# First weights ahead of x, their low parts on VectorE, and a new order for two norms and the modulation rows

## The chip, the cores and the metric

One Trainium2 chip, one core, one launch. The metric is the device time of the execution in microseconds. In the core five engines run their own instruction queues in order and wait for each other by semaphores: TensorE (matmul; PE in the profile, its weight loads PEld), VectorE (DVE), ScalarE (ACT), GpSimd (POOL) and SyncE (SP, which here only issues loads and stores). ScalarE issues some loads too.

## The reference, cut to what matters

The program is a two-layer transformer block followed by a hybrid layer, on 512 tokens of width 1024. The change touches what happens before the first attention-like mixer can start:

```python
# layer 0 of the first block
h = rms_norm(x, mix_norm_g[0])                   # x: 512 x 1024
z = h @ hg_w_in[0]                               # q, f (slots 0 to 5), i, memory query, g
# keys and values of the memory, layers 0 and 1
kv = rms_norm(mem, mem_norm_g[layer]) @ w_mem_kv[layer]      # mem: 256 x 1024
# modulation of the second block, used much later
mod_l = silu(c) @ w_ada + b_ada                  # 1024 -> 3072
mod_c = silu(c_ctx) @ w_ada + b_ada
```

Everything after that (the mixer, the output projection, two convolution networks, the latent attention, the hybrid layer) is the same before and after.

## The kernel before

**Matmuls in three parts.** Every float32 operand is split into a high part (rounded to the fast 4-byte matmul format) and a low part (the rest); a product is high x high + high x low + low x high (`three`, L385; `first_slot`, L403 to L405). Weights come in slots of 128 x 2048 (1 MB) through a pair of buffers (`wraw`, `whi`, `wlo`). For each slot s: SyncE loads `wraw` as soon as the low part of slot s-2 is done; ScalarE makes `whi` (`conv`, L1215), for s of 2 and more only after TensorE has finished slot s-2; GpSimd makes `wlo` (L1099) with a subtraction; TensorE then waits for `lo_ready`, s+1, and for the bank that VectorE empties (`emptied`), and runs 48 matmuls of 512 columns. The order on every engine is written out by hand.

**The start.** SyncE loads two quarters of x, the weights of slot 0, two quarters of x, the weights of slot 1. TensorE transposes x by chunks of 128 columns (L477; eight chunks over two banks). For each chunk VectorE copies it out (L1728) and makes its low part (`lo_x`, L1723), ScalarE makes the high part (`hi_x`, L1229) and the squares (L1238), VectorE adds the squares up (`add_sq`). x is used before its norm is known: the first slot runs on unnormed x, and `take_z0` (L1762) multiplies the result by the norm's factor `rstdn` as it empties the bank. Right behind slot 0 TensorE sums the squares over the partitions (`norm_sum`, L483 and L485), and transposes the memory (L546).

**Slots 0 to 5** are the query and the forget projections. Between them TensorE works off the twelve modulation slots (`ada_slot`, L465): each takes 1 MB of `w_ada` from three buffers, and ScalarE issues these loads (`load_ada`, L1203) at fixed places of its own queue. After slot 1 TensorE sums the memory's squares (L553), and ScalarE makes the factor (`rnorm(1)`); behind this in ScalarE's queue stand the loads 5 and 6, used after slot 2.

**The modulation rows** (`arow`, two rows in each of four groups of 32 partitions) are turned after slot 5 by 24 matmuls of two columns with a selection matrix (L570), which also add the four groups up.

**Slots 6 to 9** are the memory's keys and values (`mem_proj`): the memory, normed, is split by VectorE (L1791, L1686) and ScalarE (L1225, `hi`), eight chunks for each layer, and the slots of a layer wait for all eight (`split_done`). VectorE empties the bank of slot 6 into `km0` and that of slot 7 into `vm0`; slot 8 waits for the first, slot 9 for the second.

Of the kernel before, what the change touches and what calls it, by code (L numbers as in the profile page):

```python
# [19 lines left out]
AX = mybir.AxisListType.X  # L20
# [43 lines left out]
for _name, _c in VEC:  # L64
# [4 lines left out]

CON = [("ones", 128), ("ident", 128), ("inv", 1), ("e1", 1), ("e64", 1), ("e192", 1), ("sel", 2), ("qks", 1), ("qke", 1), ("b64", 128), ("rot", 128), ("causal", 128), ("winmask", 128),  # L70
       ("lvl", 448)]
# [26 lines left out]
def build(nc, dr, out):  # L98
# [120 lines left out]
    with ExitStack() as ctx:  # L219
        def sem(name):  # L220
            return ctx.enter_context(nc.semaphore(name))
# [23 lines left out]
        cs_zero = sem("cs_zero")  # L245
        ada_used, ada_cs, ada_row, ada_t, mod_ready = (sem(n) for n in ("ada_used", "ada_cs", "ada_row", "ada_t", "mod_ready"))
        bm_ready, ctx_used = sem("bm_ready"), sem("ctx_used")
# [77 lines left out]
        def _(sp):  # L325
            def load_x(q):
                sp.dma_start(xtok[:, :, 256 * q:256 * q + 256],
                             dr["x"].rearrange("a (t p) d -> p (a t) d", p=P)[:, :, 256 * q:256 * q + 256]).then_inc(x_in[q], 16)
# [19 lines left out]

            load_x(0)
            load_x(1)  # L350
            load(0, dr["w0"][0])
            load_x(2)
            load_x(3)
            load(1, dr["w0"][1])
# [22 lines left out]
        def _(pe):  # L377
# [101 lines left out]

            def norm_sum(n):  # L480

                pe.wait_ge(sq_added, 8 * n + 7)
                mm(ps[:, 7, :], cc("ones"), sqacc, start=True, stop=False)  # L483
                pe.wait_ge(sq_ready, 8 * n + 8)
                mm(ps[:, 7, :], cc("ones"), tb[1], start=False, stop=True).then_inc(sum_ready, 1)  # L485

# [46 lines left out]
            def mid_slot(s):  # L533
                if s > 1:
                    pe.wait_ge(emptied, s - 1)
                pe.wait_ge(lo_ready, s + 1)
                plain(s % 2).then_inc(used, 1)

            first_slot(S_Z0, 0, nx_lo)
            norm_sum(0)  # L540
            pe.wait_ge(m_in, 16)
            for n in range(4):
                pe.wait_ge(ev, 8 + n - 1)
                for j in range(4):
                    k, mt = 2 * n + j // 2, j % 2
                    last = nc.tensor.transpose(ps[:, 4 + n % 2, j * P:(j + 1) * P], mtok[:, mt, k * P:(k + 1) * P], cc("ident"))  # L546
                last.then_inc(tr, 1)
            pe.wait_ge(ada_cs, 1)
            for a in range(2):
                ada_slot(a)  # L550
            mid_slot(1)
            pe.wait_ge(msq_added, 8)
            mm(ps[:, 4, 0:NMEM], cc("ones"), msq[:, 2, :], start=True, stop=True).then_inc(sum_ready, 1)  # L553
            for a in range(2, 4):
                ada_slot(a)
            mid_slot(2)
            for a in range(4, 7):
# [7 lines left out]
            mid_slot(5)  # L565
            for tt in range(4):
                nc.tensor.transpose(ps[:, 5, 48 + tt:49 + tt], rstdn[0:1, tt * P:(tt + 1) * P], cc("ident")[0:1, 0:1])
            pe.wait_ge(ada_row, 6)
            for n in range(24):
                last = mm(ps[:, 5, 2 * n:2 * n + 2], arow[:, n // 2, n % 2 * P:n % 2 * P + P], cc("sel"), start=True, stop=True)  # L570
            last.then_inc(ada_t, 1)

# [521 lines left out]
        def _(pool):  # L1094
# [17 lines left out]
            nc.gpsimd.memset(cspad[:], 0.0).then_inc(cs_zero, 1)  # L1112
            lo_many(0, S_M + 4)
            for s in range(S_Z0B, S_Z0B + 5):
# [77 lines left out]
        def _(act):  # L1192
# [58 lines left out]
            def x_chunk(k):  # L1251
                act.wait_ge(ev, k + 1)
                hi_x("mix0", k)
            squares(0, x_chunk, range(4))
            conv_upto(0)
            act.dma_start(con[:, NC0:NC], dr["con"][:, NC0:NC]).then_inc(k_in, 16)
            act.dma_start(mtok[:], dr["mem"].rearrange("a (t p) d -> p (a t) d", p=P)).then_inc(m_in, 16)
            for a in range(3):
                load_ada(a)
            squares(0, x_chunk, range(4, 8))  # L1260
            act.wait_ge(k_in, 16)
            conv_upto(1)
            rnorm(0, ps[:, 7, :], rstdn[:], 1.0 / D, cc("e1"))
            conv_upto(2)
            for n in range(8):
                act.wait_ge(ev, 8 + n // 2 + 1)
                if n >= 2:
                    act.wait_ge(msq_added, n - 1)
                A(msq[:, n % 2, :], memT[:, n, :], ACT.Square).then_inc(msq_ready, 1)
            load_ada(3)  # L1270
            load_ada(4)
            conv_upto(3)
# [9 lines left out]
            for l in range(2):  # L1282
                conv_upto(5 + l)
                for k in range(8):
                    hi(mh[l][:, k, :], wd=NMEM)
            conv_upto(7)

# [386 lines left out]
        def _(dve):  # L1674
# [46 lines left out]
            def lo_x(nx, g, k):  # L1721
                dve.wait_ge(nx_hi, 8 * nx + k + 1)
                STT(out=hl[:, k, :], in0=xT[:, k, :], scalar=vv(g, k), in1=hh[:, k, :].bitcast(F32),  # L1723
                    op0=ALU.mult, op1=ALU.subtract).then_inc(nx_lo, 1)

            for n in range(8):
                dve.wait_ge(tr, n + 1)
                V.tensor_copy(xT[:, n, :], ps[:, 4 + n % 2, :]).then_inc(ev, 1)  # L1728
                if n >= 1:
                    lo_x(0, "mix0", n - 1)  # L1730
                    add_sq(0, n - 1)
            lo_x(0, "mix0", 7)
            add_sq(0, 7)

# [30 lines left out]
            def ada_rows(r):  # L1765

                dve.wait_ge(ada_used, 2 * r + 2)
                V.tensor_copy(arow[:, 2 * r:2 * r + 2, :].rearrange("p a b -> p (a b)"), ps[:, 6 + r % 2, :]).then_inc(ada_row, 1)

            for n in range(4):  # L1770
                dve.wait_ge(tr, 8 + n + 1)
                V.tensor_copy(memT[:, 2 * n:2 * n + 2, :].rearrange("p a b -> p (a b)"), ps[:, 4 + n % 2, :]).then_inc(ev, 1)
            dve.wait_ge(rstd_ready, 1)
            take_z0(0)
            ada_rows(0)
# [620 lines left out]
def constants():  # L2396
# [93 lines left out]
```

## Time and profile before

| | before |
|---|---|
| runs, us | 1913.60, 1920.86, 1916.12 (median 1916.12) |
| profiled execution: its time, its span | 1913.97, 1912.2 |
| mean granted clock of TensorE | 0.984 |
| first matmul of slot 0 | 20.56 us from the start of the span |
| end of slot 5, of slot 9 | 105.55, 140.36 us |

How to read the rows below. A row of the timeline has the start (us from the start of the span), the duration, the engine (a q behind it: its queue, issuing), the line of the kernel, the operation, output<-input, shape and count, and in brackets how long the engine had been idle and whom it waited for. A row of the windows has the stretch, its length, the busy time and the number of instructions of the engines that were asked for (in the order PE, PEld, DVE, ACT, POOL), then the granted TensorE clock as a share of full speed (1.00 is 2.4 GHz, 0.50 is 1.2 GHz), the busy share of the DMA engines and GB/s. A row by lines has the line, the engine, the operation and the shapes, busy us and mean ns of one, and the idle time before.

### The profile page before, as it was taken

How to read it: one execution, taken by the hardware profiler on the slowest of the kernel's cores; microseconds unless marked ns; L12 is line 12 of the kernel's file. 1: busy time of each engine (PE TensorE's matmuls, PEld its weight loads, DVE VectorE, ACT ScalarE, POOL GpSimd, SP SyncE). 2: the span in 40 equal slices, each digit the busy share in tenths (PEclk: the TensorE clock that was granted, in tenths of full speed). 3: DMA queues.
4: the chain of work that ended last, by engine and by line, in shares of the span. 5: the costliest groups of instructions: out<-in, count | busy, mean ns of one | idle time of the engine just before them, and what ended most of it. 6: DMA issues, size and time to landing. Idle time of an engine off the chain costs nothing.

```text
span 1912.2 us, 24551 instructions
## 1 busy us (share of the span) xinstructions
PE 1833.1 (96%) x9601; PEld 1485.2 (78%) x9601; DVE 904.5 (47%) x1280; ACT 729.8 (38%) x959; POOL 725.2 (38%) x226
## 2 busy tenths in 40 slices
PE   7999988999999999999999999998889999999988
PEld 5799766888888887666888888886777778878876
DVE  5135775555653116664465654005426725413553
ACT  4143144445554224553455554223124532222323
POOL 2243821434434443330444433443224334433421
PEclk8989999999999999999999999999999999999999
DMA  6723101232232232120222232223131122332121
GB/s 258 268 93 106 46 23 45 89 108 90 88 103 76 101 112 68 42 75 8 88 90 107 88 110 76 90 98 110 66 77 45 45 88 88 102 110 89 66 88 44
DMA packets 28663, 170.30 MB, mean 89 GB/s; under 512 B 2992, under 2 KB 5296, under 8 KB 12208
## 3 DMA queue, kind: packets, MB, share of 16 engines
q1 hardware_dynamic: 25200, 151.20, 23.2%
q10 hardware_dynamic: 3392, 18.09, 2.9%
q8 instruction: 52, 0.85, 0.2%
q14 instruction: 19, 0.16, 0.0%
HBM read 167.18 MB, written 2.10 MB: 89 GB/s over the span
## 4 chain that ended last, share of the span: by engine, by line
PE 66%; issue 17%; POOL 7%; DVE 6%; ACT 2%; DMA 0%; POOLq 0%; DVEq 0%; ACTq 0%
PE ps L385 40%; PE ps L768 12%; POOL wlo L1099 5%; POOL hk L1125 1%; DVE scr L2167 1%; PE ps L1020 1%; PE ps L1030 1%; PE ps L1003 1%; PE ps L1032 1%; PE ps L1031 1%; PE ps L859 1%; PE ps L509 1%; PE ps L511 1%; PE ps L510 1%; DVE scr L2360 1%
## 5 line engine op out<-in xcount | busy, mean ns | idle before, releaser
L1099 POOL TENSOR_TENSOR wlo<-wraw,whi 128x2048 fp32r<-128x2048 f32 (+3 forms) x153 | 650.0, 4249 | 1066.3 <-ACT whi L1215 1048.4
L385 PE MATMUL ps<-hh,whi 128*128 128x512 f32 x1344 | 527.5, 392 | 2.3 <-DVE sig L2337 1.6
L385 PE MATMUL ps<-hh,wlo 128*128 128x512 f32 x1344 | 523.1, 389 | 0.0
L385 PE MATMUL ps<-hl,whi 128*128 128x512 f32 x1344 | 523.1, 389 | 0.0
L1215 ACT ACTIVATE whi<-wraw 128x2048 fp32r<-128x2048 f32 (+3 forms) x149 | 265.1, 1779 | 382.9 <-PE ps L385 307.6
L385 PEld LDWEIGHTS ps<-hh,whi 128*128 128x128 f32 x1344 | 252.3, 188 | 58.8 <-issue 3.6
L385 PEld LDWEIGHTS ps<-hl,whi 128*128 128x128 f32 x1344 | 252.4, 188 | 53.0 <-issue 1.2
L385 PEld LDWEIGHTS ps<-hh,wlo 128*128 128x128 f32 x1344 | 252.3, 188 | 52.7
L2003 DVE SCALAR_TENSOR_TENSOR scr<-ps,vec,scr 128x510 f32<-128x510 f32 (+1 forms) x176 | 120.2, 745 | 93.1 <-ACT scr L1417 93.1
L768 PE MATMUL ps<-gh,whi 128*128 128x512 f32 x352 | 137.1, 390 | 1.3 <-DVE gl L2018 1.3
L768 PE MATMUL ps<-gh,wlo 128*128 128x512 f32 x352 | 136.9, 389 | 0.0
L768 PE MATMUL ps<-gl,whi 128*128 128x512 f32 x352 | 136.9, 389 | 0.0
L2030 DVE TENSOR_TENSOR xT<-xT,ps 128x512 f32<-128x512 f32 x16 | 11.0, 688 | 205.1 <-PE ps L768 205.1
L768 PEld LDWEIGHTS ps<-gh,whi 128*128 128x128 f32 x352 | 66.1, 188 | 15.6 <-issue 2.1
L768 PEld LDWEIGHTS ps<-gh,wlo 128*128 128x128 f32 x352 | 66.1, 188 | 13.8
L768 PEld LDWEIGHTS ps<-gl,whi 128*128 128x128 f32 x352 | 66.1, 188 | 13.8
L2015 DVE TENSOR_TENSOR scr<-scr 128x512 f32<-128x512 f32 x44 | 67.2, 1527 | 4.6
L1999 DVE TENSOR_TENSOR ps<-ps,rstdn 128x512 f32<-128x512 f32 x44 | 30.8, 699 | 76.2 <-PE ps L385 56.1
L1417 ACT ACTIVATE scr<-ps,vec 128x512 f32<-128x512 f32 x88 | 62.9, 765 | 0.0
L1229 ACT ACTIVATE hh<-xT,vec 128x512 fp32r<-128x512 f32 x32 | 23.0, 719 | 94.3 <-DVE xT L2030 55.6
L1422 ACT ACTIVATE gh<-scr 128x512 f32 x44 | 27.8, 632 | 77.6 <-DVE scr L2015 77.6
L1215 ACT ACT_TABLE_LOAD x22 | 28.2, 1283 | 58.5 <-PE ps L385 58.5
(442 smaller groups left out, 2814.1 us busy)
## 6 DMA issues: line engine op xcount, KB each, us to landing
wraw<-in_w SPq DMA_DIRECT2D x63, 1024.0 KB, 4.9
wraw<-in_w0b SPq DMA_DIRECT2D x26, 1024.0 KB, 4.9
wraw<-in_w1o SPq DMA_DIRECT2D x26, 1024.0 KB, 5.0
wraw<-in_wd SPq DMA_DIRECT2D x32, 704.0 KB, 4.0
ada<-in_wada ACTq DMA_DIRECT2D x12, 1024.0 KB, 6.9
xtok<-in_x SPq DMA_DIRECT2D x4, 512.0 KB, 8.0
out<-ytok SPq DMA_DIRECT2D x2, 1024.0 KB, 4.2
wraw<-in_w SPq DMA_DIRECT2D x3, 576.0 KB, 3.8
```

The costliest lines, as they stand in the source:

```text
L385: last = mm(o, l, r, start=(k == 0 and n == 0), stop=(k == K - 1 and n == 2))
L509: mm(o, w_(0, k), act(0, k), start=(j == 0), stop=False)
L510: mm(o, w_(0, k), act(1, k), start=False, stop=False)
L768: last = mm(ps[:, 4 + n, :], (whi, wlo)[a][:, par, k * P:(k + 1) * P], (gh, gl)[b][:, 11 * hf + k, :], start=(hf == 0 and k == 0 and m == ...
L1099: nc.gpsimd.tensor_tensor(wlo[:, s % 2, 0:wd], wraw[:, s % 2, 0:wd], whi[:, s % 2, 0:wd].bitcast(F32), ALU.subtract).then_inc(lo_ready, 1)
L1215: A(whi[:, s % 2, 0:wd], wraw[:, s % 2, 0:wd], ACT.Copy).then_inc(hi_ready, 1)
L1229: A(hh[:, k, :], xT[:, k, :], ACT.Copy, scale=vv(g, k)).then_inc(nx_hi, 1)
L1417: A(scr[:, 2 * u + ab, :], ps[:, 2 * par + ab, :], ACT.Identity, bias=vec[:, bass.ds(2 * i + col, 1)], scale=vec[:, bass.ds(2 * i + wc, 1) ...
L1422: A(gh[:].rearrange("p c t -> p (c t)")[:, bass.ds((2 * i + u) * T, T)], scr[:, 2 * u, :], ACT.Copy).then_inc(f_hi, 1)
L1999: TT(pa, pa, rstdn[:], ALU.mult).then_inc(f_sc, 1)
L2003: STT(out=dst[:, d:T], in0=src[:, 0:T - d], scalar=vec[:, bass.ds(2 * i + col, 1)], in1=dst[:, d:T], op0=ALU.mult, op1=ALU.add).then_inc(s ...
L2015: TT(a, a, b, ALU.mult).then_inc(f_g, 1)
```

## The change

SyncE loads the weights of slot 0 ahead of x. The low parts of slots 0 and 1 move from GpSimd to VectorE (`lo_w`), within and behind the eight chunks of x. The squares of x come behind the chunks; the norm's sum goes from behind slot 0 to behind slot 1. The memory is transposed after the modulation slots 2 and 3, ahead of slot 2, and its squares are summed after slot 2. The modulation rows are turned by 24 transposes in two lots, 16 ahead of slot 6 and 8 ahead of slot 8, and VectorE adds the four groups up (`ada_groups`). On ScalarE the conversion of slot 7 and on VectorE the emptying of slot 5 go into the splits of the memory's second layer.

```diff
 # SyncE
-            load_x(0)
-            load_x(1)
             load(0, dr["w0"][0])
-            load_x(2)
-            load_x(3)
+            for q in range(4):
+                load_x(q)
             load(1, dr["w0"][1])
 # TensorE
             first_slot(S_Z0, 0, nx_lo)
-            norm_sum(0)
-            pe.wait_ge(m_in, 16)
-            for n in range(4):
...
             pe.wait_ge(ada_cs, 1)
             for a in range(2):
                 ada_slot(a)
             mid_slot(1)
+            norm_sum(0, 4)
+            for a in range(2, 4):
+                ada_slot(a)
+            pe.wait_ge(m_in, 16)
+            for n in range(4):
+                pe.wait_ge(ev, 8 + n - 1)
+                if n == 1:
+                    pe.wait_ge(rstd_ready, 1)
+                for j in range(4):
+                    k, mt = 2 * n + j // 2, j % 2
+                    last = nc.tensor.transpose(ps[:, 5 - n % 2, j * P:(j + 1) * P], mtok[:, mt, k * P:(k + 1) * P], cc("ident"))
+                last.then_inc(tr, 1)
+            mid_slot(2)
             pe.wait_ge(msq_added, 8)
             mm(ps[:, 4, 0:NMEM], cc("ones"), msq[:, 2, :], start=True, stop=True).then_inc(sum_ready, 1)
-            for a in range(2, 4):
-                ada_slot(a)
-            mid_slot(2)
             for a in range(4, 7):
                 ada_slot(a)
             mid_slot(3)
...
-            for tt in range(4):
-                nc.tensor.transpose(ps[:, 5, 48 + tt:49 + tt], rstdn[0:1, tt * P:(tt + 1) * P], cc("ident")[0:1, 0:1])
+            def ada_transposes(n0, n):
+                for j in range(n0, n0 + n):
+                    b, c = 4 + (j - n0) // 4, (j - n0) % 4 * P
+                    last = nc.tensor.transpose(ps[:, b, c:c + P], arow[:, j // 2, j % 2 * P:j % 2 * P + P], cc("ident"))
+                last.then_inc(ada_t, 1)
             pe.wait_ge(ada_row, 6)
-            for n in range(24):
-                last = mm(ps[:, 5, 2 * n:2 * n + 2], arow[:, n // 2, n % 2 * P:n % 2 * P + P], cc("sel"), start=True, stop=True)
-            last.then_inc(ada_t, 1)
+            ada_transposes(0, 16)
...
             mem_proj(0)
+            pe.wait_ge(ada_sum, 1)
+            for tt in range(4):
+                nc.tensor.transpose(ps[:, 6, tt:tt + 1], rstdn[0:1, tt * P:(tt + 1) * P], cc("ident")[0:1, 0:1])
+            ada_transposes(16, 8)
             mem_proj(1)
 # GpSimd
-            lo_many(0, S_M + 4)
+            lo_many(2, S_M + 2)
 # ScalarE
-            squares(0, x_chunk, range(4))
             conv_upto(0)
+            for k in range(4):
+                x_chunk(k)
...
             for a in range(3):
                 load_ada(a)
-            squares(0, x_chunk, range(4, 8))
+            for k in range(4, 8):
+                x_chunk(k)
             act.wait_ge(k_in, 16)
             conv_upto(1)
-            rnorm(0, ps[:, 7, :], rstdn[:], 1.0 / D, cc("e1"))
+            squares(0, lambda k: None)
             conv_upto(2)
+            load_ada(3)
+            load_ada(4)
+            rnorm(0, ps[:, 4, :], rstdn[:], 1.0 / D, cc("e1"))
             for n in range(8):
...
                 A(msq[:, n % 2, :], memT[:, n, :], ACT.Square).then_inc(msq_ready, 1)
-            load_ada(3)
-            load_ada(4)
             conv_upto(3)
             rnorm(1, ps[:, 4, 0:NMEM], msq[:, 2, :], 1.0 / D, cc("e1"))
             load_ada(5)
...
                     hi(mh[l][:, k, :], wd=NMEM)
-            conv_upto(7)
+                    if l == 1 and k == 1:
+                        conv_upto(7)
 # VectorE
+            def lo_w(s):
+                dve.wait_ge(hi_ready, s + 1)
+                TT(wlo[:, s, :], wraw[:, s, :], whi[:, s, :].bitcast(F32), ALU.subtract).then_inc(lo_ready, 1)
             for n in range(8):
                 dve.wait_ge(tr, n + 1)
                 V.tensor_copy(xT[:, n, :], ps[:, 4 + n % 2, :]).then_inc(ev, 1)
+                if n == 1:
+                    lo_w(0)
                 if n >= 1:
                     lo_x(0, "mix0", n - 1)
-                    add_sq(0, n - 1)
             lo_x(0, "mix0", 7)
-            add_sq(0, 7)
+            lo_w(1)
+            for n in range(8):
+                add_sq(0, n)
...
+            dve.wait_ge(rstd_ready, 1)
+            take_z0(0)
             for n in range(4):
                 dve.wait_ge(tr, 8 + n + 1)
-                V.tensor_copy(memT[:, 2 * n:2 * n + 2, :].rearrange("p a b -> p (a b)"), ps[:, 4 + n % 2, :]).then_inc(ev, 1)
-            dve.wait_ge(rstd_ready, 1)
-            take_z0(0)
+                V.tensor_copy(memT[:, 2 * n:2 * n + 2, :].rearrange("p a b -> p (a b)"), ps[:, 5 - n % 2, :]).then_inc(ev, 1)
             ada_rows(0)
...
                 for k in range(8):
+                    if l == 1 and k == 4:
+                        take_z0(5)
...
                 flush()
-                if l == 0:
-                    take_z0(5)
-            dve.wait_ge(ada_t, 1)
-            link(V.tensor_copy(rtok, ps[:, 5, 48:52]))
-            link(TT(mod.rearrange("p (n c) -> p n c", c=2), ps[:, 5, 0:48].rearrange("p (n c) -> p n c", c=2),
+            ada_groups(0, 4)
+            ada_groups(4, 2)
+            link(V.tensor_copy(rtok, ps[:, 6, 0:4]))
+            dve.wait_ge(ada_sum, 2)
+            link(TT(mod.rearrange("p (n c) -> p n c", c=2), mod.rearrange("p (n c) -> p n c", c=2),
                     vv("bada", 0, 24).unsqueeze(2).to_broadcast([P, 24, 2]), ALU.add))
             TS(gsc, mod[:, 16:32], 1.0, None, ALU.add).then_inc(mod_ready, 1)
```

`ada_groups(b0, n)` waits for its lot of transposes and adds, with one `tensor_reduce` over n banks, the four groups of 32 rows into `mod`.

## Rows read from the trace of the kernel before

**Rows 1.** The page, part 1: busy time of each engine.
```profile
PE 1833.1 (96%) x9601; PEld 1485.2 (78%) x9601; DVE 904.5 (47%) x1280; ACT 729.8 (38%) x959; POOL 725.2 (38%) x226
```
**Rows 2.** Windows of all engines, with the granted clock.
```profile
20.50:26.10 5.60, 5.54 (x13) 4.40 (x14) 5.55 (x9) 3.18 (x5) 0.00 (x1) 0.50 1.01 429
34.20:38.50 4.30, 3.95 (x25) 2.36 (x25) 1.81 (x3) 2.37 (x3) 0.00 (x0) 1.00 0.48 196
...
114.40:118.70 4.30, 4.30 (x22) 4.30 (x23) 1.23 (x6) 2.10 (x2) 2.13 (x1) 0.54 0.00 0
...
176.80:178.60 1.80, 0.00 (x0) 0.00 (x1) 1.66 (x4) 1.78 (x1) 0.00 (x0) 1.00 0.00 0
...
179.80:183.40 3.60, 3.60 (x20) 3.60 (x19) 0.23 (x1) 0.00 (x0) 3.53 (x1) 0.53 0.02 5
```
**Rows 3.** Timeline of the start, up to the first matmul of slot 0.
```profile
5.48 1.94 PE L477 MATMUL ps<-con,xtok 128*128 128x128 f32 x8 [5.48 <-DMA xtok<-in_x]
...
7.23 1.28 ACT L1249 ACT_TABLE_LOAD   x1
...
11.91 0.66 PE L477 MATMUL ps<-con,xtok 128*128 128x128 f32 x4 [2.39 <-DMA xtok<-in_x]
...
15.99 4.51 POOL L1099 TENSOR_TENSOR wlo<-wraw,whi 128x2048 fp32r<-128x2048 f32 x1 [14.94 <-ACT whi L1215]
...
20.56 0.80 PE L403 MATMUL ps<-hh,whi 128*128 128x512 f32 x1 [2.83 <-POOL wlo L1099]
```
**Rows 4.** By lines (first row) and timeline: VectorE operations of three sizes.
```profile
L1728 DVE COPY xT<-ps 128x512 f32<-128x512 f32 x8 | 5.5, 686 | 6.8 <-PE ps L477 6.8
...
14.61 0.75 DVE L1723 SCALAR_TENSOR_TENSOR hl<-xT,vec,hh 128x512 fp32r<-128x512 f32 x1
...
1773.39 1.22 DVE L2324 TENSOR_TENSOR xw<-xc 128x1024 f32<-128x1024 f32 x1
```
**Rows 5.** Timeline round the memory's norm, and windows of the loads.
```profile
44.13 14.51 SPq L359 DMA_DIRECT2D wraw<-in_w  x2
...
51.34 0.59 PE L553 MATMUL ps<-msq,con 128*128 128x256 f32 x2
...
53.36 0.46 ACT L1243 ACTIVATE msq<-ps,con 128x256 f32<-128x256 f32 x1
...
53.85 1.29 ACTq L1203 DMA_DIRECT2D ada<-in_wada  x2
...
64.83 2.80 PE L465 MATMUL ps<-ada,cspad 128*32 128x256 f32 x48
...
43.90:45.80 1.90, 1.00 0.42 82
45.80:54.40 8.60, 1.00 0.89 351
```
**Rows 6.** Timeline from the end of slot 5 to the end of slot 9.
```profile
101.73 1.90 ACT L1215 ACTIVATE whi<-wraw 128x2048 fp32r<-128x2048 f32 x1
...
103.71 4.54 POOL L1099 TENSOR_TENSOR wlo<-wraw,whi 128x2048 fp32r<-128x2048 f32 x1 [18.30 <-ACT whi L1215]
...
105.88 8.42 PE L570 MATMUL ps<-con,arow 128*128 128x2 f32 x48
...
106.86 2.07 DVE L1791 SCALAR_TENSOR_TENSOR scr<-memT,vec,msq 128x256 f32<-128x256 f32 x2
...
128.76 0.36 PE L385 MATMUL ps<-mh,whi 128*128 128x256 f32 x1 [1.02 <-POOL wlo L1099]
...
134.59 0.30 PE L385 MATMUL ps<-whi,mh 128*128 128x256 f32 x1
...
140.36 1.02 PE L603 MATMUL ps<-scr,con 128*128 128x512 f32 x2
```
**Rows 7.** Timeline late in the kernel: VectorE and GpSimd meeting on SBUF operands.
```profile
1777.33 5.40 POOL L1099 TENSOR_TENSOR wlo<-wraw,whi 128x2048 fp32r<-128x2048 f32 x1 [17.18 <-ACT whi L1215]
...
1778.19 5.09 DVE L2328 TENSOR_TENSOR xw<-xw,xc 128x512 f32<-128x512 f32 x1
```

More of the change, by code:

```diff
@@ L67 @@
 NV = _n
-CON = [("ones", 128), ("ident", 128), ("inv", 1), ("e1", 1), ("e64", 1), ("e192", 1), ("sel", 2), ("qks", 1), ("qke", 1), ("b64", 128), ("rot", 128), ("causal", 128), ("winmask", 128),
+CON = [("ones", 128), ("ident", 128), ("inv", 1), ("e1", 1), ("e64", 1), ("e192", 1), ("qks", 1), ("qke", 1), ("b64", 128), ("rot", 128), ("causal", 128), ("winmask", 128),
        ("lvl", 448)]
@@ L245, in build @@
         cs_zero = sem("cs_zero")
-        ada_used, ada_cs, ada_row, ada_t, mod_ready = (sem(n) for n in ("ada_used", "ada_cs", "ada_row", "ada_t", "mod_ready"))
+        ada_used, ada_cs, ada_row, ada_t, ada_sum, mod_ready = (
+            sem(n) for n in ("ada_used", "ada_cs", "ada_row", "ada_t", "ada_sum", "mod_ready"))
         bm_ready, ctx_used = sem("bm_ready"), sem("ctx_used")
@@ L478, in _, with norm_sum @@
                 last.then_inc(tr, 1)
-            def norm_sum(n):
+            def norm_sum(n, b=7):
                 pe.wait_ge(sq_added, 8 * n + 7)
-                mm(ps[:, 7, :], cc("ones"), sqacc, start=True, stop=False)
+                mm(ps[:, b, :], cc("ones"), sqacc, start=True, stop=False)
                 pe.wait_ge(sq_ready, 8 * n + 8)
-                mm(ps[:, 7, :], cc("ones"), tb[1], start=False, stop=True).then_inc(sum_ready, 1)
+                mm(ps[:, b, :], cc("ones"), tb[1], start=False, stop=True).then_inc(sum_ready, 1)
             def out_slots(S, q, early=False, act=None, order=range(8)):
@@ L539, in _ @@
             first_slot(S_Z0, 0, nx_lo)
-            norm_sum(0)
-            pe.wait_ge(m_in, 16)
-            for n in range(4):
[L543 to L547, printed above, removed]
             pe.wait_ge(ada_cs, 1)
@@ L1768, in ada_rows, with ada_groups @@
                 V.tensor_copy(arow[:, 2 * r:2 * r + 2, :].rearrange("p a b -> p (a b)"), ps[:, 6 + r % 2, :]).then_inc(ada_row, 1)
+            def ada_groups(b0, n):
+                dve.wait_ge(ada_t, b0 // 4 + 1)
+                V.tensor_reduce(mod[:, 8 * b0:8 * b0 + 8 * n].rearrange("p (n c) -> p n c", c=2),
+                                ps[:, 4:4 + n, :].rearrange("p b (n g r) -> p (b n) r g", g=4, r=32)[:, :, 0:2, :],
+                                AX, ALU.add).then_inc(ada_sum, 1)
+            dve.wait_ge(rstd_ready, 1)
+            take_z0(0)
             for n in range(4):
                 dve.wait_ge(tr, 8 + n + 1)
-                V.tensor_copy(memT[:, 2 * n:2 * n + 2, :].rearrange("p a b -> p (a b)"), ps[:, 4 + n % 2, :]).then_inc(ev, 1)
-            dve.wait_ge(rstd_ready, 1)
-            take_z0(0)
+                V.tensor_copy(memT[:, 2 * n:2 * n + 2, :].rearrange("p a b -> p (a b)"), ps[:, 5 - n % 2, :]).then_inc(ev, 1)
             ada_rows(0)
@@ L2415, in constants @@
         c["lvl"][:, 64 * l:64 * l + 64] = i[:, None] // h == 2 * (t // h)[None, :]
-    for g in range(4):
-        c["sel"][32 * g, 0] = c["sel"][32 * g + 1, 1] = 1
     c["qks"][:64], c["qks"][64:] = 1, 1 / 192
```

## The prediction

> **What bounds the kernel now.** I read the page's busy times first: TensorE is busy 96% of the span, the other engines under half [rows 1]. So a change can only pay where TensorE waits or works slowly, and it touches only the first 140 us. There I read the windows and the timeline for three kinds of loss. First, TensorE's real work starts at 20.56, when GpSimd's low part of slot 0 (15.99 to 20.50) is done [rows 3]. Second, the clock: it was granted at 0.50 from 20.50 to 26.10, at 0.54 from 114.40 to 118.70, and a stretch of 1.80 us without a matmul (176.80) was followed by 3.6 us at 0.53 [rows 2]. Third, the memory part: the 24 selection matmuls take 8.42 us and slot 8 waits 1.02 us for GpSimd [rows 6]. Between 20.56 and the end of slot 5 (105.55) TensorE has no gap to win. I go along TensorE's queue and ask at each place what comes last there now.
>
> **Start: -0.6 us.** Between the landings of x's first quarter (5.48) and third (11.91) the queue brought a quarter, slot 0's weights and a quarter, 2 MB in 6.4 us, 3.2 us a MB [rows 3]. Weights first puts x's first quarter at 5.4 + 3.2 = 8.6; the third stays where it was, since the same bytes stand ahead of it. ScalarE's table load ends at 8.51 before [rows 3]; the vector load ahead of it shares the bus with the weights, so I put the first conversion at 9.7 and, at 1.90 (slot 6's [rows 6]), its end at 11.6. VectorE's subtraction on 2048 columns is not in the trace: 512 take 0.69, 1024 take 1.22 [rows 4], so each 512 more take 0.53 and 2048 take 2.3, against GpSimd's 4.51 [rows 3]. Bounds: 1.2 (as for 1024) to 4.5 (as on GpSimd). It ends at 13.9, where GpSimd's ended at 20.50. But TensorE's queue holds all transposes of x ahead of slot 0, in two banks, so the last chunk's wait for VectorE's copy of the sixth. After the subtraction VectorE has four pairs of copy and low part (0.69 and 0.75, some 1.3 a pair as they overlap a little): 13.9 + 5.2 = 19.1, and with the last four transposes (0.66 [rows 3], more at half clock) slot 0 starts at 19.9 to 20.0. Copies are late next. Bounds: 18.8 (x early) to 20.9. The cold stretch behind it stays. ScalarE's issue of five loads now stands behind its fourth chunk and delays chunk 5; four chunks are then ready, 10 us of slot 0 at half clock, and cover it. The constants' two columns that go I cost at nothing.
>
> **Norm sum behind slot 1, memory behind slots 2 and 3: +0.35 us.** The same instructions, moved. The squares of x now run on ScalarE and VectorE behind chunk 8 and are done near 33, under slots 0 and 1. New is that the first memory copy stands on VectorE behind the emptying of slot 0, which waits for the norm's factor; the third lot of transposes waits for that copy, half a copy's time (0.69 [rows 4]). Bounds 0 to 1.
>
> **Modulation loads 5 and 6: +8.5 us.** The largest term. ScalarE issues them behind `rnorm(1)`, which waits for the memory's sum L553. Before, that sum came after slot 1 and the loads were issued at 53.85, 11 us ahead of their use at 64.83 [rows 5]. Now the sum stands after slot 2, and slots 4, 5, 6 of the modulation right behind it; the loads stay where they are in ScalarE's queue. Let T be the end of slot 2: sum to T + 0.6, logarithm 0.46, issue at T + 1.15. Queued behind these on TensorE are slot 3 and all that follows. At about the same time, T + 0.35, SyncE issues the weights of slot 5: they wait for slot 3's low part, whose conversion stands on ScalarE behind the eight memory squares (from the norm's factor on, 8 us of copies and adds on VectorE, 1.9 and 4.6, against TensorE's 3 us of transposes and the 11 us of slot 2, 53.85 to 64.83 [rows 5]; good to a microsecond). So three 1 MB loads flow together. Such a case is in the trace: a weight load issued at 44.13 and two modulation loads behind it; bytes flow from 45.80, and 351 GB/s over 8.60 us are the 3 MB [rows 5]. So T + 0.35 + 1.7 + 8.6 = T + 10.7 for load 6, 0.9 for its slot (2.80 / 3 [rows 5]), and slot 3 starts at T + 11.7 instead of T + 0.6 + 2.8 = T + 3.3. The cost is 8.4, I take 8.5. Lower bound, if ScalarE's loads go first: T + 1.15 + 1.7 + 2 x 2.87 + 0.9 = T + 9.5, 6.2 us. Upper bound 9.5, if each also trails.
>
> **Clock after that wait: +2.2 us.** TensorE does 1 us of work in some 9. After a pause of 1.80 us 3.6 us ran at half speed; after a long thin stretch 4.3 us at 114.40 and 5.6 at 20.50 did [rows 2]. Half of each is lost: 1.8, 2.15, 2.8. I take 2.2.
>
> **Memory part: +0.6 us.** Let Z be the end of slot 5. Removed: 8.42 us of selection matmuls and the slow start of slot 6 behind them; slot 9 ended at Z + 34.8 [rows 6]. Added: 16 and 8 transposes, at some 0.13 each (the 4.30 us from 34.20 on hold the norm sum's 1.7 and sixteen with a short wait [rows 2]), so 2.1 and 1.0. If that were all, slots 6 to 9 of 5.8 each (128.76 to 134.59 [rows 6]) would end near Z + 27. They don't, because of VectorE. An operation of it on two SBUF inputs waits out a whole GpSimd operation: 5.09 us in place of 0.69, and 2.07 for two of 0.48 at 106.86 [rows 6, 7]; and where both want it they take turns, as GpSimd's 5.40 shows, which let one VectorE operation end and then held the next [rows 7]. Now: slot 6's low part runs to 108.25, Z + 2.7 [rows 6], so slot 6 runs Z + 2.8 to 8.5. VectorE has begun the second layer's splits and stands still until Z + 2.7, gets one operation in, and then GpSimd takes slot 7's low part, whose conversion was moved forward to Z (1.90): to Z + 7.7. VectorE then does splits 3 and 4 (1.6), and only then the emptying of slot 5 (1.3), done at Z + 10.6. Slot 7 needs that: it waits 2.1 us and ends at Z + 16.4. The last split's high part is done at Z + 14, behind it on ScalarE slot 8's conversion (1.9), then GpSimd to Z + 20.6. TensorE's 8 transposes end at Z + 17.8. The bias sum on `mod`, which took PSUM and now has two SBUF inputs, waits for GpSimd until Z + 20.6; behind it on VectorE is the copy of `km0`, done at Z + 21.9. Slot 8 runs Z + 22 to 27.8. Slot 9's conversion stands on ScalarE behind the square of `km0`: Z + 22.5, + 1.9 + 4.6 = Z + 29.1; slot 9 ends at Z + 34.9. So 8 us of TensorE work go and come back as waits ahead of slots 7, 8 and 9. The wait ahead of slot 8 (4 us) is long enough to drop the clock; part of that is hidden by the wait ahead of slot 9: + 0.6. Bounds: -2.5 (if the bias sum is not held: `km0` 2.4 us earlier) to +2; with no hold at all -7.9.
>
> **Sum.** -0.6 + 0.35 + 8.5 + 2.2 + 0.6 = +11.05. The profiled execution took 1913.97 (span 1912.2 and 1.8 around it), so 1925.0. That execution is 2.15 below the median of the runs, 1916.12, from which it would be 1927.2. I forecast 1926, between the two.
>
> **Rivals.** A, *the memory part pays*: VectorE is not held, slots 6 to 9 run close together (-7.9 at the most), the two loads come at their lower bound (+6.2, clock +1.8): -0.6 + 0.35 + 8.0 - 7.9 = -0.15, or 1913.8; with half of that gain +3.8, 1917.8. For it: transposes and matmuls fit without a gap on TensorE. Against it: the held operations [rows 6, 7]. It decides when slot 5 is emptied before Z + 8.5. B, *the loads are in time*: then the largest term and its clock go: +0.35 in all without A, 1914.3, and with all of A -8.2, 1905.8. Against it: the wait for the sum is in ScalarE's queue ahead of them. C, *transposes leave the clock low*: the memory's transposes and modulation slots ahead of slot 2 then count as a pause, and slot 2 begins at half speed, 3.6 us, 1.8 lost [rows 2]; 1927.8. Against it: the stretch 34.20 to 38.50, with the norm sum and sixteen transposes, kept 1.00 [rows 2]. The Trainium skill (TensorE: Matmul & The Clock Gate, Part 4: PE-mode transpose) says that transposes do not bring TensorE to its full clock; by that rule C would hold, and the trace's stretch at 1.00 does not bear it out.
>
> **How the numbers follow.** Forecast 0.55, A 0.22, C 0.16, B 0.07. A measurement tells some 0.5%, 9.6 us, from no change. The forecast's own range, with the terms' bounds, is 1920 to 1931 and lies above + 9.6 in three quarters of its chance: slower 0.41 of it and 0.16 of C, 0.57; same 0.14, A's 0.22 and most of B, 0.39; faster 0.04. The range 1914 to 1932 takes in C and the upper half of A.
>
> **What would show it.** Slot 0's first matmul near 20, behind a 2.3 us subtraction on VectorE; TensorE idle ahead of the modulation slots 5 and 6, released by loads, 8 to 9 us in all, and a half clock behind it; gaps ahead of slots 7, 8, 9; slot 9's end some 35 us after slot 5's. I am wrong if these loads are issued before slot 2 ends, or if slot 9 ends nearer Z + 27.

## The result, and the profile after

The changed kernel takes 1921.25 us (median of 20 runs, 1917.93 to 1924.86); the kernel before, run beside it, 1915.53 (20 runs, 1911.80 to 1920.86). The ratio is 1.0030, with a 95% interval of 1.0023 to 1.0037: slower by 5.7 us, 0.3%, which is less than the 0.5% that the prediction named as what can be told from no change, but the interval lies above 1. The forecast was 1926 us, 4.75 too high; its working was made against one profiled execution and gave +11.05 us. The number alone does not tell the forecast from half of rival A (1917.8, 3.45 too low); e1 and e2 below do. One execution of e8 took 3061 us at a mean granted clock of 0.555 and enters no ratio.

The profiled execution of the changed kernel took 1918.15 us (span 1916.4), against 1913.97 (1912.2) before. Here is the page's first part, to be held against [rows 1]: TensorE is still the bound, and the other engines' sums hardly moved.

```profile
PE 1825.7 (95%) x9577; PEld 1478.4 (77%) x9577; DVE 910.9 (48%) x1284; ACT 730.2 (38%) x959; POOL 713.3 (37%) x224
```

So the sums say nothing of the loss (TensorE's busy time even fell by 7.4 us); the waits of TensorE in the first 215 us do. Four rows are picked from that view; the columns are what TensorE's line waited for, us in total, times, the longest.

```profile
PE ps L464 <- DMA ada<-in_wada: 7.2, 2, 6.6
PE ps L384 <- DVE km L1834: 3.7, 1, 3.7
...
PE ps L384 <- DVE hk L1780: 1.4, 1, 1.4
PE ps L384 <- POOL wlo L1106: 1.1, 1, 1.1
```

The first is the modulation waiting for its weights, the other three are the gaps ahead of slots 8, 7 and 6. The first comes from these rows, picked from the timeline around the end of slot 2 (start, duration, engine and line, output<-input, count, in brackets the idle time before and what ended it); they answer to [rows 5].

```profile
60.86 0.59 PE L557 MATMUL ps<-msq,con 128*128 128x256 f32 x2
61.38 1.07 PE L464 MATMUL ps<-ada,cspad 128*32 128x256 f32 x16
61.46 0.33 SPq L358 DMA_DIRECT2D wraw<-in_w  x1
61.49 0.47 ACT L1250 ACTIVATE msq<-ps,con 128x256 f32<-128x256 f32 x1 [4.88 <-PE ps L557]
62.00 0.82 ACTq L1210 DMA_DIRECT2D ada<-in_wada  x2
69.06 1.94 PE L464 MATMUL ps<-ada,cspad 128*32 128x256 f32 x16 [6.61 <-DMA ada<-in_wada]
71.54 1.94 PE L464 MATMUL ps<-ada,cspad 128*32 128x256 f32 x16 [0.55 <-DMA ada<-in_wada]
73.41 0.80 PE L384 MATMUL ps<-hh,whi 128*128 128x512 f32 x1
```

ScalarE waits 4.88 us for the memory's sum (60.86) and only then issues the two loads (62.00), 0.54 us behind SyncE's load of slot 5's weights (61.46). The modulation slots start when their bytes have landed, at 69.06 and 71.54, and slot 3 at 73.41, 12.55 us after slot 2's end; before it was 2.7 us. The two slots take 1.94 us each where the one ahead of the wait took 1.07: TensorE came back at half clock.

Four stretches of the changed kernel show the clock; the columns are the stretch and its length, the busy time of each engine, the granted clock, the DMA share and GB/s.

```profile
64.80:74.60 9.80, 4.99 (x35) 2.36 (x36) 0.69 (x1) 0.03 (x1) 4.49 (x1) 0.50 1.01 426
111.90:114.00 2.10, 1.89 (x17) 1.65 (x15) 2.10 (x1) 1.92 (x1) 2.10 (x1) 1.00 0.00 0
133.00:136.40 3.40, 3.13 (x15) 3.16 (x16) 0.76 (x2) 2.43 (x2) 0.69 (x1) 0.54 0.90 308
182.70:186.00 3.30, 1.46 (x14) 1.47 (x14) 1.66 (x4) 1.91 (x1) 1.26 (x1) 1.00 0.00 0
```

Half clock stands where TensorE waited for the loads and behind the wait ahead of slot 8. The sixteen transposes at 111.90 kept 1.00. The last stretch is the pause of 1.8 us that in the kernel before was followed by 3.6 us at 0.53 [rows 2]; here none followed.

Where the time went, by the times at which the same work starts in the two profiles:

| point | before | after | difference |
|---|---|---|---|
| slot 0, first matmul | 20.56 | 19.29 | -1.27 |
| end of slot 0 | 34.19 | 30.75 | -3.44 |
| start of slot 2 | 53.73 | 49.88 | -3.85 |
| start of slot 3 | 67.56 | 73.41 | +5.85 |
| end of slot 5 (Z) | 105.55 | 111.89 | +6.34 |
| end of slot 9 | 140.36 | 146.29 | +5.93 |
| a later slot, 16 us behind the pause near 180 | 194.20 | 198.49 | +4.29 |

The start gains 3.4 us, the wait for the loads costs 9.7, the memory part is even, and the half clock that did not come back behind the pause gives 1.6. The slots' starts and ends are those of TensorE's matmuls.

### The profile page after: what moved, and what is told of

It is laid out like the page before. It is cut to its first block, busy times and chain, and to the rows that moved or that the text cites. A ratio compares the mean times of both kernels' runs of the same rounds, so it can differ in the third digit from the quotient of the medians.

```text
span 1916.4 us, 24501 instructions
## 1 busy us (share of the span) xinstructions
PE 1825.7 (95%) x9577; PEld 1478.4 (77%) x9577; DVE 910.9 (48%) x1284; ACT 730.2 (38%) x959; POOL 713.3 (37%) x224
## 4 chain that ended last, share of the span: by engine, by line
PE 70%; issue 13%; DVE 8%; POOL 6%; ACT 3%; DMA 1%; POOLq 0%; DVEq 0%; ACTq 0%; SPq 0%
PE ps L384 42%; PE ps L775 12%; POOL wlo L1106 4%; POOL hk L1132 1%; DVE scr L2192 1%; PE ps L1027 1%; PE ps L1037 1%; PE ps L1010 1%; PE ps L1038 1%; PE ps L1039 1%; PE ps L508 1%; PE ps L402 1%; PE ps L510 1%; PE ps L509 1%; DVE scr L2385 1%
## 5 line engine op out<-in xcount | busy, mean ns | idle before, releaser
L1106 POOL TENSOR_TENSOR wlo<-wraw,whi 128x2048 fp32r<-128x2048 f32 (+3 forms) x151 | 640.7, 4244 | 1081.9 <-ACT whi L1222 1064.0
L384 PE MATMUL ps<-hh,whi 128*128 128x512 f32 x1344 | 528.1, 393 | 2.4 <-POOL wlo L1106 2.0
L384 PE MATMUL ps<-hl,whi 128*128 128x512 f32 x1344 | 523.8, 390 | 0.0
L384 PE MATMUL ps<-hh,wlo 128*128 128x512 f32 x1344 | 523.6, 390 | 0.0
L384 PEld LDWEIGHTS ps<-hh,whi 128*128 128x128 f32 x1344 | 252.7, 188 | 59.0 <-issue 3.6
L384 PEld LDWEIGHTS ps<-hh,wlo 128*128 128x128 f32 x1344 | 252.5, 188 | 52.7
L384 PEld LDWEIGHTS ps<-hl,whi 128*128 128x128 f32 x1344 | 252.6, 188 | 52.5 <-issue 1.2
L1236 ACT ACTIVATE hh<-xT,vec 128x512 fp32r<-128x512 f32 x32 | 22.8, 719 | 95.8 <-DVE xT L2055 55.6
```

Source lines behind the costliest of these rows:

```text
L384: last = mm(o, l, r, start=(k == 0 and n == 0), stop=(k == K - 1 and n == 2))
L1106: nc.gpsimd.tensor_tensor(wlo[:, s % 2, 0:wd], wraw[:, s % 2, 0:wd], whi[:, s % 2, 0:wd].bitcast(F32), ALU.subtract).then_inc(lo_ready, 1)
L1236: A(hh[:, k, :], xT[:, k, :], ACT.Copy, scale=vv(g, k)).then_inc(nx_hi, 1)
```

## The experiments

Theory after the result: the loads 5 and 6, issued behind the sum, cost more than the whole change loses; the start gains; the memory part is neutral, because VectorE's held operations give back what the transposes save. Rival: another part (the memory part, the start) carries a good share. All edits are to the changed kernel. Times are medians, ratios are to the kernel before.

**e1: the two loads issued early.**

```diff
             rnorm(0, ps[:, 4, :], rstdn[:], 1.0 / D, cc("e1"))
+            load_ada(5)
+            load_ada(6)
             for n in range(8):
...
             rnorm(1, ps[:, 4, 0:NMEM], msq[:, 2, :], 1.0 / D, cc("e1"))
-            load_ada(5)
-            load_ada(6)
```

> The changed kernel with modulation loads 5 and 6 issued by ScalarE right behind the first norm's factor, ahead of the memory's squares. Theory (the late loads are the cost): the 6.61 + 0.55 us wait, the half clock on two modulation slots and the start of slot 3 go, some 9.8 us: 1911.5, ratio to the kernel before 0.998, and slot 3 starts about 3.4 us after slot 2's end instead of 12.55. Rival (another wait or the weights' load takes their place, or the loss lies elsewhere): 1918 or more.

Measured 1912.96 us (12 runs), ratio 0.9985 (0.9976 to 0.9993): 8.3 us below the changed kernel. The timeline of e1 at the same place:

```profile
61.90 0.59 PE L557 MATMUL ps<-msq,con 128*128 128x256 f32 x2
62.43 2.80 PE L464 MATMUL ps<-ada,cspad 128*32 128x256 f32 x48
65.15 0.50 PE L384 MATMUL ps<-hh,whi 128*128 128x512 f32 x1
```

The three modulation slots run as one row of 48 without a wait, and slot 3 starts 3.25 us after slot 2's end instead of 12.55. One move of two lines turns the change from slower to slightly faster: the largest term is shown.

**e2: the memory part as before** (selection matmuls, old order of the emptying of slot 5 and of slot 7's conversion).

```diff
-            ada_transposes(0, 16)
+            for n in range(24):
+                last = mm(ps[:, 5, 2 * n:2 * n + 2], arow[:, n // 2, n % 2 * P:n % 2 * P + P], cc("sel"), start=True, stop=True)
...
-            ada_groups(0, 4)
-            ada_groups(4, 2)
```

> The changed kernel with the memory part of before: 24 selection matmuls after slot 5, slot 5 emptied between the two layers' splits, slot 7's conversion behind them. Theory (what the transposes save comes back as waits ahead of slots 7, 8 and 9): +0.5 us, 1921 to 1923.5, slot 9 ends some 34.8 us after slot 5. Rival (the transposes' part is worth the 8 us of selection matmuls that it removes): 1929.

Measured 1921.76 (1.0036, 1.0023 to 1.0049), 0.5 us from the changed kernel and inside its spread. Slot 9 ended at Z + 34.4, as it does with the transposes. So the reordered memory part neither pays nor costs, as far as five runs tell; the 8 us of the rival are excluded.

**e3: the low parts of slots 0 and 1 back on GpSimd.**

```diff
-            lo_many(2, S_M + 2)
+            lo_many(0, S_M + 4)
...
-                if n == 1:
-                    lo_w(0)
...
-            lo_w(1)
```

> The changed kernel with the low parts of slots 0 and 1 back on GpSimd, all else as changed. Theory (the copies behind the subtraction set slot 0's start): GpSimd runs from about 10.9 to 15.5 and holds VectorE's first low part of x until then, so slot 0 starts near 21.3 instead of 19.29, TensorE pauses longer among the transposes, and slot 0 begins at half clock again (2.8 us): 1924 to 1926. Rival (VectorE's subtraction was covered by the wait for x): within 1 us of the changed kernel.

Measured 1923.64 (1.0042, 1.0029 to 1.0055), 2.4 us above the changed kernel and just below the expected 1924; the two ratios' intervals still touch, and the profile has slot 0's end 2.13 us later (32.88). The rows show why moving a subtraction of 2.28 us to an engine where it takes 4.51 costs 2 us at slot 0:

```profile
10.98 4.51 POOL L1106 TENSOR_TENSOR wlo<-wraw,whi 128x2048 fp32r<-128x2048 f32 x1 [9.93 <-ACT whi L1222]
11.55 4.49 DVE L1734 SCALAR_TENSOR_TENSOR hl<-xT,vec,hh 128x512 fp32r<-128x512 f32 x1 [0.22 <-ACT hh L1236]
16.79 2.28 PE L476 MATMUL ps<-con,xtok 128*128 128x128 f32 x8 [4.36 <-DVE xT L1743]
19.30 2.28 PE L476 MATMUL ps<-con,xtok 128*128 128x128 f32 x8 [0.24 <-DVE xT L1743]
21.24 0.78 PE L402 MATMUL ps<-hh,whi 128*128 128x512 f32 x1
22.24 0.47 PE L404 MATMUL ps<-hh,wlo 128*128 128x512 f32 x1
```

VectorE's first low part of x, 0.75 us elsewhere, is held from 11.55 to 16.04 by GpSimd's operation (10.98 to 15.49); the copies behind it come late, and with them the transposes and slot 0. The start was as expected; the expected return of before's long half clock was not: slot 0 lasted 11.64 us.

**e4: two of x's quarters ahead of the weights, as before.**

```diff
-            load(0, dr["w0"][0])
-            for q in range(4):
-                load_x(q)
+            load_x(0)
+            load_x(1)
+            load(0, dr["w0"][0])
+            load_x(2)
+            load_x(3)
```

> The changed kernel with the loads in the order of before (two quarters of x, slot 0's weights, two quarters of x), all else as changed. Theory (the weights' landing, then conversion and subtraction, set the copies): the subtraction ends near 14.6 instead of 13.4, slot 0 starts near 20.5, and TensorE, which has transposed the first chunks by 9, pauses some 5 us and is at half clock: +1.2 and up to 2.8, 1923 to 1925.5. Rival (the order of the loads is nothing, VectorE's queue decides): 1921 to 1922.

Measured 1922.05 (1.0036, 1.0023 to 1.0048): 0.8 us above the changed kernel, less than these runs tell apart, and below the theory's 1923. In the profile slot 0 starts at 20.32 instead of 19.29, as expected, and lasts 11.38 us, which again was not: full clock came back at 20.9.

**e5: e1, and the copy that empties slot 6 ahead of the bias sum.**

```diff
             ada_groups(4, 2)
+            empty(S_M)
+            V.tensor_copy(km0[:].rearrange("p a b -> p (a b)"), bank(S_M, 0)).then_inc(emptied, 1)
             link(V.tensor_copy(rtok, ps[:, 6, 0:4]))
...
-                empty(s)
-                V.tensor_copy((km0, km1)[l][:].rearrange("p a b -> p (a b)"), bank(s, 0)).then_inc(emptied, 1)
+                if l:
+                    empty(s)
+                    V.tensor_copy((km0, km1)[l][:].rearrange("p a b -> p (a b)"), bank(s, 0)).then_inc(emptied, 1)
```

> e1_loads_early with the copy of km0 on VectorE right behind the second sum of the modulation groups, ahead of the bias sum. Z is the end of slot 5. Theory (the bias sum, held by GpSimd, keeps km0 and with it slot 8 and slot 9's conversion back): slot 8 starts when GpSimd is done, Z + 20.1 instead of 21.4, slot 9 near Z + 26 instead of 28.7, slot 9 ends near Z + 31.7 instead of 34.5: 2.7 us less, 1910.3. Rival (slots 8 and 9 wait for ScalarE and GpSimd in any case): slot 9 ends within 0.5 us of Z + 34.5, 1913.

Measured 1909.48 (6 runs), ratio 0.9969 (0.9958 to 0.9981): faster than both kernels. Its rows around slot 8:

```profile
121.16 0.68 DVE L1823 COPY km<-ps 128x512 f32<-128x512 f32 x1
121.95 1.50 DVE L1826 TENSOR_TENSOR small<-small,vec 128x48 f32<-128x48 f32 x1
123.53 0.36 PE L384 MATMUL ps<-mh,whi 128*128 128x256 f32 x1 [2.54 <-POOL wlo L1106]
```

The copy no longer stands behind the held bias sum. What releases slot 8 is now GpSimd's low part, and slot 9 ends at Z + 31.8 instead of e1's 34.46. That the bias sum on two SBUF inputs held the copy is shown. But only 1.17 of these 2.66 us are the wait (slot 8 starts at Z + 20.22, in e1 at Z + 21.39). The other 1.49 are the clock: slots 8 and 9 took 11.58 us at full speed, where e1's took 13.07, some 3 of them at half clock. The profile is the fastest of e5's six runs (1907.01), and has no half clock behind the later pause either.

**e6: e1, and the emptying of slot 5 two splits earlier** (`k == 2` in place of `k == 4`).

> e1_loads_early with slot 5 emptied two splits earlier (ahead of the third split of the second layer), while GpSimd holds VectorE's splits. Theory (the emptying reads PSUM and is not held, so it costs nothing there): slot 7 starts right behind slot 6, Z + 8.7 instead of 10.3, and the splits end 1.3 us earlier; the rest of the chain passes on about 1.4: 1911.5. Rival (the emptying is held as the splits are, or the gain ends in the wait ahead of slot 8): slot 9 ends within 0.5 us of Z + 34.5, 1913.

Measured 1909.94, ratio 0.9974 (0.9962 to 0.9986). Slot 7 started at Z + 8.8 without a wait, and the gain was lost in part ahead of slot 8, where the wait grew from 3.7 to 4.23 us; slot 9 ended at Z + 33.4, 1.1 us earlier than in e1. The time fell by 3.0, more than those 1.1. The two profiled executions differ by 3.7, and the clock makes up the rest of that, in places that the edit does not touch: 1.1 in slot 0 (12.45 us in e1, 11.31 here) and 1.6 behind the pause near 175, where e1's profile has a half clock and e6's has not (b1 below). So in these two profiles the edit's own share is 1.1 us.

**e7: e5 and e6 together.**

> e5 and e6 together. Theory: the two waits are in series: slot 9 ends near Z + 30.6, 3.9 us less than e1_loads_early, 1909, ratio to the kernel before 0.9965. Rival (they cover each other): not below e5 by more than 0.5.

Measured 1910.51, ratio 0.9965 (0.9951 to 0.9978), not below e5, so in time the rival's bound held, though the intervals overlap. Slot 8 started at Z + 19.1, earliest of all, but 3.2 us of it ran at half clock (matmuls of 256 columns in 0.41 us, not 0.28), and slot 9 ended at Z + 32.2 where 30.6 was expected. Slots 8 and 9 took 13.04 us; with e5's 11.58 slot 9 would have ended at Z + 30.7. So in this profile the two waits are in series, as the theory has it, and the half clock in slot 8 takes 1.5 us back. The profiled execution is the slowest of its six; whether the gain shows in the others' time is open.

**e8: e1, with seven matmuls of 256 columns filling TensorE's idle time ahead of and between the first transposes.**

> e1_loads_early with seven matmuls of 256 columns into an unused bank, four ahead of the transposes of x and three in the pause ahead of the fifth chunk, so that TensorE is busy while it waits; they take part in no result. Theory (the start's rest is half clock: transposes at 0.28 us each and a part of slot 0 at half speed): transposes at 0.13 us, slot 0 starts 0.5 us earlier and takes 10.9 us instead of 11.4 to 12.5: 1 to 2 us less, 1911 to 1912. Rival (the clock is not lifted by them, or they push the transposes back): slot 0 ends no earlier, 1913 or more.

Measured 1914.95 (12 runs), ratio 0.9993 (0.9983 to 1.0003): a miss, 2 us above e1, as the rival has it; slot 0 ended at 32.34, in e1 at 31.77. The first sixteen transposes did run at full speed, as these rows show (eight in 1.04 us, 2.28 at half speed), but VectorE was not ready for it, TensorE waited, and half speed was back until 22.8:

```profile
9.67 1.04 PE L483 MATMUL ps<-con,xtok 128*128 128x128 f32 x8
15.21 0.63 PE L483 MATMUL ps<-con,xtok 128*128 128x128 f32 x4 [1.60 <-DVE xT L1750]
17.73 2.28 PE L483 MATMUL ps<-con,xtok 128*128 128x128 f32 x8 [0.24 <-DVE xT L1750]
22.79 0.55 PE L403 MATMUL ps<-hl,whi 128*128 128x512 f32 x1
```

**b1, b2, a1, a2: both kernels profiled twice more**, without an edit, since e3 and e4 had undone parts of the start and not brought back its long half clock.

> The kernel before, unchanged: a second profile of it, and with b2 a third. Question: slot 0 lasted 13.63 us in the profile of before (half clock 20.50 to 26.10) and 11.3 to 12.7 in the seven or more profiles of the changed kernels. Theory: that is a property of before's start, and does not vary much: first matmul of slot 0 at 20.6, slot 0's length 13.0 to 13.8 again, and behind the pause of 1.8 us near 176.8 a half clock again of about 3.6 us. Rival: the length of the half clock varies from run to run for any kernel here: slot 0 lasts anything from 11.3 to 13.7 us, and the half clock at 179.8 can be missing.

> The changed kernel, unchanged: a second profile, and with a2 a third. Theory (the start's half clock belongs to the kernel): slot 0 from 19.3, lasting 11.3 to 11.6 us; none behind the pause near 182.75. Rival (it varies from run to run): slot 0's length changes by up to 2 us between the profiles, and a half clock behind the pause near 182.75 shows up in one of them, 1.8 us lost. In both: modulation slot 5 waits 6 to 7 us for its load, slot 3 starts near 73.4, and slot 9 ends 34 to 35 us behind slot 5.

> As for b1: theory 13.0 to 13.8 us for slot 0 and a half clock behind the pause at 176.8; rival: either differs by 1 us or more from the profile of before.

> As for a1: theory 11.3 to 11.6 us for slot 0 and full clock behind the pause near 182.75; rival: either differs by 1 us or more from the first profile of the changed kernel.

Spans: before 1915.0 and 1911.3, changed 1919.6 and 1916.9. With the first profiles the means are 1912.8 and 1917.6, a difference of 4.8. Slot 0 lasted 13.26 and 13.23 us before, as expected, and 11.92 and 11.64 after, both above the expected 11.3 to 11.6. In the five runs that leave the changed start as it is (e1, e2, e5, e6, e7) it lasted 11.31 to 12.65. So it varies by 1.3 us with the start unchanged, but before's 13.23 to 13.63 lie above all eight: the difference belongs to the kernel, its size only roughly. The loads' wait came again, with slot 3 12.40 and 12.38 us behind slot 2's end. The pause, too, gave the same each time: a half clock behind it in all three profiles of before, none in the three of the changed kernel. The 48 matmuls behind it show it, first in the profile b1, then in a1:

```profile
178.50 7.22 PE L632 MATMUL ps<-hq,hk 128*128 128x128 f32 x48 [1.84 <-DVE hv L1757]
```

```profile
185.15 5.60 PE L639 MATMUL ps<-hq,hk 128*128 128x128 f32 x48 [1.85 <-DVE hv L1775]
```

The pauses are equal (1.84 and 1.85). But e1, e7 and e8 have the 7.22 and e2 to e6 the 5.60 (5.59 in e6), so it isn't the changed instructions either. Whether a short pause drops the clock depends on something that these traces do not show; it is worth 1.6 us in a time.

## Why the prediction came out as it did

The direction, the place and the size of the main loss were right; the forecast was 4.75 us too high. Its working (+11.05) lies 6.8 above the +4.29 on which the table ends. 3.8 of that is the clock: 2.2 at the start and 1.6 behind the pause near 180. The loads with the clock behind them and the memory part give 1.0 each, the earlier start of slot 0 and the norm the rest. By its steps, in the first pair of profiles:

**Start, predicted -0.6, measured -3.44** (-2.97 in the mean of the three pairs). The failed step is "The cold stretch behind it stays". These are the changed kernel's rows, which answer to [rows 3]:

```profile
8.95 1.91 ACT L1222 ACTIVATE whi<-wraw 128x2048 fp32r<-128x2048 f32 x1
11.14 2.28 DVE L1739 TENSOR_TENSOR wlo<-wraw,whi 128x2048 fp32r<-128x2048 f32 x1
14.83 2.29 PE L476 MATMUL ps<-con,xtok 128*128 128x128 f32 x8 [2.37 <-DVE xT L1743]
17.35 2.29 PE L476 MATMUL ps<-con,xtok 128*128 128x128 f32 x8 [0.23 <-DVE xT L1743]
19.29 0.78 PE L402 MATMUL ps<-hh,whi 128*128 128x512 f32 x1
19.86 0.51 PE L403 MATMUL ps<-hl,whi 128*128 128x512 f32 x1
20.21 0.39 PE L404 MATMUL ps<-hh,wlo 128*128 128x512 f32 x1
```

The subtraction on VectorE took 2.28 us, 2.3 were worked out, and the conversion 1.91; both ended a little earlier than forecast, so slot 0 began 0.65 us earlier than the forecast's 19.95. The rest, 2.2 us, is the clock: from 20.2 a matmul of 512 columns takes 0.39, not 0.63. In the second profile of before the same stretch looks so:

```profile
16.81 1.11 PE L477 MATMUL ps<-con,xtok 128*128 128x128 f32 x4 [0.69 <-DVE xT L1728]
20.76 0.80 PE L403 MATMUL ps<-hh,whi 128*128 128x512 f32 x1 [2.83 <-POOL wlo L1099]
25.19 0.60 PE L404 MATMUL ps<-hl,whi 128*128 128x512 f32 x1
25.61 0.40 PE L405 MATMUL ps<-hh,wlo 128*128 128x512 f32 x1
```

Before, the transposes end, TensorE pauses 2.83 us for GpSimd's low part, and slot 0 begins cold: full speed is back at 25.6, 4.85 us into it. In the changed kernel the pause lies ahead of the last sixteen transposes, and slot 0 follows them at once, so it begins some 4.5 us into the run of work, and the clock rises 0.9 us later. All eleven profiles with the changed order have the first matmul at full speed 0.6 to 3.5 us after slot 0's start, e3 and e4 among them, which have longer pauses (4.36 and 6.26 us), but also ahead of the transposes; the three of before have it after 4.8 to 5.7. My reading is that the transposes take a part of the half clock in slot 0's place. That is an order seen in 14 profiles; no run put a pause back between transposes and slot 0 alone, so this cause is argued and not shown. Nor is the order all: in e1, e5 and e8 it took 3.1 to 3.5 us. There the transposes had reached full speed earlier and lost it again, as these rows of e5 show:

```profile
14.95 0.63 PE L476 MATMUL ps<-con,xtok 128*128 128x128 f32 x4 [2.38 <-DVE xT L1743]
16.12 1.12 PE L476 MATMUL ps<-con,xtok 128*128 128x128 f32 x4 [0.54 <-DVE xT L1743]
```

Four took 0.63 us, the next four 1.12, and up to there TensorE had run nothing but transposes. (The row at 11.91 in [rows 3] is such a one too: four in 0.66 us.) The Trainium skill (TensorE: Matmul & The Clock Gate, Part 4: PE-mode transpose) says that transposes don't bring TensorE to its full clock. The trace of e5 differs, with its 0.63 us. Rival C falls with slot 2 of the changed kernel, which follows modulation slots and the memory's sixteen transposes, and takes 0.40 us for its second matmul, not 0.63:

```profile
50.19 0.40 PE L384 MATMUL ps<-hl,whi 128*128 128x512 f32 x1
```

**Norm and memory, predicted +0.35, measured about +0.1.** Slot 2 began 0.41 us earlier still, and 0.6 of the memory's sum had left that stretch for the next. TensorE waited 0.47 us for the memory copy, within the bounds, where it had waited 0.35 for it before.

**Loads, predicted +8.5, measured +9.2.** From T, slot 2's end, the last modulation slot began at T + 10.7, exactly the forecast's landing of load 6; slot 3 began at T + 12.55, not T + 11.7, since that last slot ran at half clock, 1.94 us in place of 0.9. The step was right in its cause (e1) and size; the clock's part of it was booked elsewhere. (Its own addends make 8.2, not 8.4: 10.7 + 0.9 is 11.6 and 0.6 + 2.8 is 3.4.)

**Clock after that wait, predicted +2.2, measured +0.5.** The half clock was there, 0.50 up to 74.6, but TensorE spent most of it waiting and in the two modulation slots; only three matmuls of slot 3 were slow. With the slow modulation slot of the step above, this step and that one make 9.7, and 10.7 were forecast. The step's mistake is one with the start's: I let the cold stretch begin with the large slot, not with whatever work comes first.

**Memory part, predicted +0.6, measured -0.4.** Here the mechanism stood point by point:

```profile
110.14 9.34 POOL L1106 TENSOR_TENSOR wlo<-wraw,whi 128x2048 fp32r<-128x2048 f32 x2 [18.30 <-ACT whi L1222]
110.39 4.61 DVE L1697 TENSOR_TENSOR ml<-scr,mh 128x256 fp32r<-128x256 f32 x1 [0.89 <-ACT mh L1232]
115.04 4.72 DVE L1817 SCALAR_TENSOR_TENSOR scr<-memT,vec,msq 128x256 f32<-128x256 f32 x1
129.95 2.08 DVE L1824 TENSOR_TENSOR small<-small,vec 128x48 f32<-128x48 f32 x1
114.86 0.35 PE L384 MATMUL ps<-mh,whi 128*128 128x256 f32 x1 [1.07 <-POOL wlo L1106]
122.21 0.39 PE L384 MATMUL ps<-whi,mh 128*128 128x256 f32 x1 [1.37 <-DVE hk L1780]
133.27 0.55 PE L384 MATMUL ps<-mh,whi 128*128 128x256 f32 x1 [3.68 <-DVE km L1834]
146.29 1.02 PE L610 MATMUL ps<-scr,con 128*128 128x512 f32 x2
```

With Z = 111.89 slots 6, 7, 8 start at Z + 2.97, 10.3 and 21.4, and slot 9 ends at Z + 34.4; forecast were 2.8, 10.6, 22 and 34.9. Under two GpSimd operations (9.34 us) VectorE got exactly two operations done, 4.61 and 4.72 us where 0.42 and 0.48 are usual. Rival A (VectorE not held) falls with these rows and with e2, and by its own mark: slot 5 was emptied at Z + 10.3, not before Z + 8.5. Rival B falls with the wait of 6.61 us.

**And +1.6 us less, which no step had:** the half clock behind the pause near 180 was gone, in all three pairs; that this belongs to the change is not shown, since e1 has it with the same instructions there. The terms measured, -3.44 + 0.1 + 9.2 + 0.5 - 0.4, make the +5.9 at slot 9's end within rounding; less 1.6 that is the +4.3 that the table ends on, and the profiled times differ by 4.2. In the mean of the three pairs slot 9 ends 6.4 us later, less 1.6 that is 4.8, by which the spans differ too. The medians differ by 5.7; the 0.9 between is not explained, and is less than what the spans of three profiles of one kernel differ by (1911.3 to 1915.0).

## What to carry to other kernels

When an operation is moved behind a new point in one engine's queue, list the transfers that the other engines issue behind their own wait for it: two loads left behind a wait cost 9 us, and two lines moved gave 8.3 back. When a pause is to be expected, ask which work comes first behind it: with transposes there, slot 0 was 0.6 to 2.3 us shorter than before here, though no run tested that order by itself. And of two operations in one queue, the one that TensorE needs goes ahead of the one that another engine's operation can hold (e5: 1909.5 us, 0.3% below the kernel before, a part of it the clock).

## What was not expected of the hardware

A pause of 1.84 us was followed by half clock in all three profiles of the kernel before and in e1, e7 and e8, and one of the same length was not in the other eight. One profiled execution (e7) reads a mean granted clock of 0.938, where the profile after has 0.988. That is no slower TensorE: from 400 to 500 us the column reads 0.95 in e7 and 1.00 in e5, with 443 matmuls in both, and the mean of the 1344 matmuls `hl` x `whi` at L384 is 389 ns in both. First e7's row, then e5's:

```profile
400.00:500.00 100.00, 100.00 (x443) 82.81 (x442) 57.79 (x73) 53.48 (x55) 41.91 (x10) 0.95 0.27 94
```

```profile
400.00:500.00 100.00, 100.00 (x443) 82.81 (x442) 57.33 (x73) 53.73 (x56) 41.59 (x9) 1.00 0.28 98
```

And the granted clock reads 1.00 in windows at the start of the trace (before the first change is recorded), while transposes and matmuls there last as long as at 0.50: in the changed kernel's profile eight transposes took 2.29 us at 14.83, with 1.00 in the column. In both places the durations are to be read, not that column.
